# Silu and sigmoid by ScalarE's own functions, table sets chosen by hand, and no drains on TensorE, in a two-layer hybrid decoder step

## What was changed

Silu and sigmoid are one ScalarE instruction each, read straight from the bank (in the convolution from SBUF); ScalarE releases the bank, and VectorE's sums, reciprocals and products for them are gone. ScalarE loads its table sets by explicit instructions: one set has Exp and Ln, another Silu, another the sigmoid. TensorE no longer drains after a unit: the loads of the ring wait for the bank that got the unit's last product, and in the expert loop for semaphores on the last matmul of gate, up and down. The down matrix of a phase's first expert is asked for ahead of the loop. The mixing scratch of the second gate has two buffers instead of one.

```diff
@@ TensorE
-            def done(name):
-                W.drain().then_inc(slot_used[ring_slot(name)[0]], 1)
...
-                    done(name)
+                    last_product(name, (g - 1) % 2, ("qk", g - 1))
...
                         for k in range(KD):
                             last = W.matmul(bk[which], xsT[:, s, k, :], w[:, k, :], start=(k == 0), stop=(k == KD - 1))
-                        if which == 0:
-                            last.then_inc(slot_used[MOE_SLOT[0]], 1)
-                    last.then_inc(gate_up, 1)
-                    W.drain().then_inc(slot_used[MOE_SLOT[1]], 1)
+                        last.then_inc((gate_done, gate_up)[which], 1)
...
                     last.then_inc(down_ok, 1)
-                    W.drain().then_inc(slot_used[MOE_SLOT[2]], 1)
@@ the loads of the ring
+        def last_product(name, bank, key):
+            plan["last", name] = (bank, key)
+        def slot_read(eng, no):
+            bank, key = plan.get(("last", UNITS[no][0]), (0, None))
+            banks[bank].wait(eng, key)
...
-                    sp.wait_ge(slot_used[s], n + 1)
+                    if n:
+                        slot_read(sp, UNIT_NO[name] - RING)
...
-                    sp.wait_ge(slot_used[MOE_SLOT[which]], j + (PHASE_USES[which] + 1))
+                    if isinstance(j, int) and j == 0:
+                        slot_read(sp, len(UNITS) - RING + which)
+                    else:
+                        sp.wait_ge((gate_done, gate_up, down_ok)[which], j)
...
                     pair(first, expert(first))
+                    load_expert(2, expert(first), first)
@@ ScalarE
+            LOG_EXP, SILU, SIGMOID = "natural_log_exp_and_others", "silu_and_others", "sigmoid_and_others"
+            functions = a.preload_act_table_set
+            functions(LOG_EXP)
...
+                    functions(SILU)
                     banks[1].wait(act, ("rg", t))
                     if t >= 2:
-                        banks[1].wait_freed(act, ("rg", t - 2))
+                        signal("gated").wait(act, t - 2)
                     lo = odd_at(t)
-                    signal("erg").mark(a.activation(erg[lo:lo + n, t % 2, :], bk[1][lo:lo + n, :], ACT.Exp, scale=-1.0), t)
+                    banks[1].release(a.activation(rgs[0:n, t % 2, :], bk[1][lo:lo + n, :], ACT.Silu), ("rg", t))
+                    functions(LOG_EXP)
                     rsq(("gn", t), n, gvar, gln, grs)
...
+                functions(SILU)
                 for g in range(NCT + 1):
...
-                        if g >= 3:
-                            signal("conv").wait(act, g - 3)
-                        signal("ce").mark(a.activation(ce[:, (g - 1) % 2, :], cb_[:, (g - 1) % 2, :], ACT.Exp, scale=-1.0), g - 1)
+                        k, c = g - 1, cb_[:, (g - 1) % 2, :]
...
+                        if k < 9:
+                            last = a.activation(conv[:, k, :], c, ACT.Silu)
+                        else:
+                            a.activation(conv[0:64, 9, :], c[0:64], ACT.Silu)
+                            last = a.activation(conv[64:128, 10, :], c[64:128], ACT.Silu)
+                        signal("conv").mark(last, k)
+                    if g in (3, 5, NCT):
+                        functions(LOG_EXP)
...
+                    if g in (3, 5):
+                        functions(SILU)
...
                     for r in range(4):
                         segs(r)
+                    functions(SILU)
+                    if t == SAMPLE:
+                        signal("out_ssmp").wait(act, "out")
                     for h in range(2):
                         banks[h].wait(act, ("z", t, h))
-                        if t:
-                            banks[h].wait_freed(act, ("z", t - 1, h))
                         lo = h * odd_at(t)
-                        signal("ez").mark(a.activation(ez[lo:lo + n, 512 * h:512 * h + 512], bk[h][lo:lo + n, :], ACT.Exp, scale=-1.0), (t, h))
+                        banks[h].release(a.activation(zs[0:n, 512 * h:512 * h + 512], bk[h][lo:lo + n, :], ACT.Silu), ("z", t, h))
+                    functions(LOG_EXP)
...
+                functions(SIGMOID)
                 for g in range(32):
...
-                    banks[g % 2].release(a.activation(ge[:, g % 2, :], bk[g % 2][:, 0:HALF], ACT.Exp, scale=-1.0), ("gate", g))
+                    banks[g % 2].release(a.activation(ge[:, g % 2, :], bk[g % 2][:, 0:HALF], ACT.Sigmoid), ("gate", g))
+                functions(LOG_EXP)
...
+                functions(SILU)
                 act.sem_inc(out_ok, 2)
...
-                    a.activation(fe, bk[0], ACT.Exp, scale=-1.0).then_inc(sig_e, 1)
+                    a.activation(fe, bk[0], ACT.Silu).then_inc(sig_e, 1)
@@ VectorE, the expert tile (rg, z, the convolution and the gates lose their sum, reciprocal and product likewise)
                 def act_tile(s, j):
-                    dve.sem_clear(moe_chain)
                     dve.wait_ge(sig_e, j + 1)
-                    ts(fe, fe, 1.0, None, ALU.add).then_inc(moe_chain, 1)
-                    dve.wait_ge(moe_chain, 1)
-                    v.reciprocal(fe, fe).then_inc(moe_chain, 1)
-                    dve.wait_ge(moe_chain, 2)
                     if not isinstance(j, int) or j > 1:
                         dve.wait_ge(act_T, j - 1)
-                    tt(fa[:, s, :], bk[0], fe, ALU.mult).then_inc(moe_chain, 1)
-                    dve.wait_ge(moe_chain, 3)
-                    tt(fa[:, s, :], fa[:, s, :], bk[1], ALU.mult).then_inc(acted, 1)
+                    tt(fa[:, s, :], fe, bk[1], ALU.mult).then_inc(acted, 1)
```

More of the change, by code:

```diff
@@ L298, in build @@
         T = Carve(arena, tmp0, ARENA)
-        vt, rgs, erg, ktok, sc = T(2, RET_W), T(2, RET_W), T(2, RET_W), T(2, RET_W), T(2, RET_W)
+        vt, rgs, ktok, sc = T(2, RET_W), T(2, RET_W), T(2, RET_W), T(2, RET_W)
         ret_o, ret_c, ret_q = T(RET_W), T(RET_W), T(RET_W)
@@ L306, in build @@
         xr = T(2, CONV_K - 1 + SEQ + DEC_B * (DEC_S + 3))
-        cb_, ce = T(2, TOK), T(2, TOK)
+        cb_ = T(2, TOK)
         T = Carve(arena, tmp0 + 8 * P_SSD, ARENA)
@@ L314, in build @@
         dtx = ud.rearrange("p a b -> p (a b)")
-        ge, mix2 = xs[:, 0:2 * HALF].rearrange("p (a b) -> p a b", a=2), xdt[:, 0:HALF]
+        ge, mix2 = (x[:, 0:2 * HALF].rearrange("p (a b) -> p a b", a=2) for x in (xs, xdt))
         T = Carve(arena, tmp0, ARENA)
@@ L347, in build @@
         slot_loaded = [sem(f"slot_loaded{i}") for i in range(RING)]
-        slot_used = [sem(f"slot_used{i}") for i in range(RING)]
         engines_done, layer_cleared, aside = sem("engines_done"), sem("layer_cleared"), sem("aside")
@@ L359, in build @@
         out_stored = [sem(f"out_stored{s}") for s in range(2)]
+        gate_done = sem("gate_done")
         x_T, x_Tc, gate_up, sig_e, acted, act_T, act_Tc, down_ok, out_ok = (
@@ L362, in build @@
                              "down_done", "out_copied"))
-        moe_chain = sem("moe_chain")
         LATE = ("slots", "dve_step", "rows_ready", "combined", "next_sq", "next_var", "next_ln", "next_rs")
-        loop_sems = xrow_in + out_stored + [x_T, x_Tc, gate_up, sig_e, acted, act_T, act_Tc, down_ok, out_ok, moe_chain]
+        loop_sems = xrow_in + out_stored + [x_T, x_Tc, gate_done, gate_up, sig_e, acted, act_T, act_Tc, down_ok, out_ok]
         block = ctx.enter_context(nc.Block())
@@ L384, in need_unit @@
             pe.wait_ge(slot_loaded[s], 16 * (n + 1))
-        def unit_done(ins, name):
-            ins.then_inc(slot_used[ring_slot(name)[0]], 1)
+        def last_product(name, bank, key):
[3 more added lines that the diff above has]
+            banks[bank].wait(eng, key)
         def win(name):
@@ L405, in _ @@
             with sp.Fori(0, DEPTH) as L:
-                for s in range(RING):
-                    sp.sem_inc(slot_used[s], 1)
                 def unit(name):
                     s, n = ring_slot(name)
-                    sp.wait_ge(slot_used[s], n + 1)
+                    if n:
+                        slot_read(sp, UNIT_NO[name] - RING)
                     n = unit_rows(name) // P * UNITS[UNIT_NO[name]][2]
@@ L487, in load_tiles, with ahead @@
                     load_rows(first + 1, 1, first if first else None)
+                    def ahead(j, s, e, e_next, last=False):
+                        pair(j + 1, e_next)
+                        if not last:
+                            load_rows(j + 2, s, j + 1)
+                        if not isinstance(j, int) or j > first:
+                            load_expert(2, e, j)
                     if first == 0:
-                        with sp.Fori(0, (count - 2) // 2) as t2:
+                        for s in range(2):
+                            ahead(s, s, s, s + 1)
+                        with sp.Fori(0, (count - 4) // 2) as t2:
                             for s in range(2):
[L491 to L495, removed]
-                    else:
[L497 to L503, removed]
```

(77 more changed lines are left out.)

## The program it belongs to

```python
proj = rmsnorm(x, ln1_g) @ w_in                      # q k v rg z xbc dt g_ret g_ssd
on = groupnorm(retention(rotary(q), rotary(k), v)) * ret_gn_g
ret_y = (silu(rg) * on) @ w_ret_out
conv = silu(causal_conv4(xbc) + conv_b)              # 1280 channels
xs, bm, cm = split(conv)
dt = softplus(dt_raw + dt_bias)
y = ssd(xs, dt, bm, cm, -exp(a_log)) + d_skip * xs
ssd_y = (rmsnorm_2_groups(y * silu(z)) * ssd_norm_g) @ w_ssd_out
m = sigmoid(g_ret) * ret_y + sigmoid(g_ssd) * ssd_y
x = x + m @ w_o
t = rmsnorm(x, ln2_g)                                # router: top group of 4, top 2 of its 4 experts
x = x + sum_over_2_experts(weight * ((silu(t @ w_gate[e]) * (t @ w_up[e])) @ w_down[e]))
```

## Where the time went without the edit

| what | value |
|---|---|
| time, median of 3 | 2511.21 us |
| the profiled execution, its own time | 2515.42 us |
| span of the profile | 2513.4 us, 20974 instructions |
| TensorE matmuls | 2190.6 us (87%), mean granted clock 0.92 |
| VectorE / ScalarE / GpSimd | 1129.3 / 395.5 / 190.1 us |
| reciprocal of the experts, 128x512, line 1647 | 32 of 3353 ns |
| reciprocal of the convolution, 128x576, line 1413 | 20 of 3753 ns |
| reciprocal of the gates, 128x288, line 1526 | 64 of 1953 ns |
| chain that ended last | PE 48%, issue 19%, DVE 13%, PEld 11%, DMA 3%, ACT 2%, POOL 2% |
| DMA | 379.82 MB, mean 151 GB/s |

### One profiled run, no edit

The page is one execution under the profiler, slowest core; times in us unless marked ns, Lnnn a source line. Parts: engine busy times, 40 slices in busy tenths (PEclk is TensorE's granted clock), DMA queues, the critical chain, the costliest instruction groups (busy, mean ns, idle before and its releaser), DMA issues.

```text
span 2513.4 us, 20974 instructions
## 1 busy us (share of the span) xinstructions
PE 2190.6 (87%) x7874; PEld 1291.4 (51%) x7874; DVE 1129.3 (45%) x1701; ACT 395.5 (16%) x861; POOL 190.1 (8%) x208
## 2 busy tenths in 40 slices
PE   6989898899994799999289898989999938999981
PEld 5656654577752344444066475545777424444430
DVE  3476967644323222332234778766443232232223
ACT  2211232200011000101112122331000210010011
POOL 0420022100001000000100101210000010000001
PEclk9998988799997899999699898888999969999995
DMA  6842100112112588887350121010131036888863
GB/s 248 246 131 101 70 1 8 81 51 101 67 67 95 219 320 319 320 321 267 126 217 34 78 78 70 0 55 34 58 127 67 34 126 259 319 314 323 320 242 131
DMA packets 44587, 379.82 MB, mean 151 GB/s; under 512 B 4838, under 2 KB 5094, under 8 KB 26316
## 3 DMA queue, kind: packets, MB, share of 16 engines
q1 hardware_dynamic: 30028, 326.13, 34.9%
q0 software_dynamic: 9856, 35.66, 4.6%
q10 hardware_dynamic: 4608, 16.78, 1.6%
HBM read 319.29 MB, written 59.26 MB: 151 GB/s over the span
## 4 chain that ended last, share of the span: by engine, by line
PE 48%; issue 19%; DVE 13%; PEld 11%; DMA 3%; ACT 2%; POOL 2%; PEldq 1%; POOLq 0%; SPq 0%; DVEq 0%; ACTq 0%
PE psum L561 23%; PE psum L572 12%; PEld psum L927 7%; PEld psum L941 3%; DVE arena L1413 3%; DVE arena L1403 2%; PE psum L755 2%; PE psum L551 2%; PE psum L927 1%; PE psum L583 1%; PE psum L741 1%; PE psum L801 1%; PEld psum L915 1%; PE psum L941 1%; PEldq L943 1%
## 5 line engine op out<-in xcount | busy, mean ns | idle before, releaser
L561 PE MATMUL psum<-arena,ring 128*128 128x288 f32 x2944 | 731.5, 411 | 2.6 <-issue 1.1
L561 PEld LDWEIGHTS psum<-arena,ring 128*128 128x128 f32 x2944 | 563.1, 192 | 169.0 <-issue 13.6
L927 PE MATMUL psum<-ring,arena 128*128 128x512 f32 x1024 | 454.3, 602 | 3.3 <-DVE arena L1660 2.8
L572 PE MATMUL psum<-ring,arena 128*128 128x512 f32 x768 | 337.4, 595 | 2.6 <-DVE arena L1534 2.6
L927 PEld LDWEIGHTS psum<-ring,arena 128*128 128x128 f32 x1024 | 195.3, 193 | 241.7 <-issue 238.1
L941 PE MATMUL psum<-ring,arena 128*128 128x512 f32 x512 | 229.6, 602 | 16.8 <-DMA ring<-in_w_down 16.3
L572 PEld LDWEIGHTS psum<-ring,arena 128*128 128x128 f32 x768 | 144.3, 191 | 183.6 <-issue 183.6
L1645 DVE TENSOR_SCALAR arena<-arena 128x512 f32<-128x512 f32 x32 | 13.6, 426 | 498.4 <-ACT arena L1165 498.4
L941 PEld LDWEIGHTS psum<-ring,arena 128*128 128x128 f32 x512 | 96.5, 194 | 128.5 <-issue 128.5
L551 PE MATMUL psum<-const,arena 128*128 128x128 f32 (+4 forms) x512 | 74.7, 295 | 97.0 <-DVE arena L1257 65.1
L1526 DVE RECIPROCAL arena<-arena 128x288 f32<-128x288 f32 x64 | 125.0, 1953 | 2.2
(11 more groups left out here) (260 smaller groups left out, 1868.1 us busy)
## 6 DMA issues: line engine op xcount, KB each, us to landing
ring<-in_w_dense SPq DMA_DIRECT2D x32, 2048.0 KB, 7.9
ring<-in_w_gate SPq DMA_DIRECT2D x32, 2048.0 KB, 7.7
ring<-in_w_up SPq DMA_DIRECT2D x32, 2048.0 KB, 7.6
ring<-in_w_down SPq DMA_DIRECT2D x32, 2048.0 KB, 8.6
arena<-slot_in SPq DMA_DIRECT2D x32, 512.0 KB, 8.3
slot_out<-arena ACTq DMA_DIRECT2D x32, 512.0 KB, 8.1
slot_in<-zero POOLq DMA_DIRECT2D x24, 512.0 KB, 11.7
out<-arena SPq DMA_DIRECT2D x5, 2048.0 KB, 6.3
```

The source lines that it names most:

```text
L561: last = W.matmul(b.ap[:, 0:HALF], w[:, k, cc * P:cc * P + P], rhs[:, k, half * HALF:(half + 1) * HALF], start=(k == 0), stop=(k == lhs_k ...
L572: last = W.matmul(b.ap[0:rows(t), :], src[:, k, tok(t)], win(name)[:, k, :], start=(k == 0), stop=(k == KD - 1))
L927: last = W.matmul(bk[which], xsT[:, s, k, :], w[:, k, :], start=(k == 0), stop=(k == KD - 1))
```

## On the chip

Faster: a run takes 4.7% less time than it did.

The changed kernel takes 2393.77 us (median of 4, 2386.74 to 2397.69); the kernel before took 2512.44 us beside it. The ratio is 0.9528, with a 95% interval of 0.9499 to 0.9556: about 119 us less.

The account below looks back on a forecast made before the run. TensorE's rows cover 87% of the span, so only gaps in its work and its clock can give time. Terms of 50, 9, 18, 52 and 8 us total 137 us, so about 2374 us, range 2330 to 2425.

Parts of the forecast that it names:

- The expert tiles: Expert loop: two drains cost about 1.75 us of each 23.2 us tile; some 30 of 32 tiles gain, 50 us.
- VectorE under the down matmuls: Expert loop: sum, Silu and products lay behind the down matmuls, so the drains are what ends a tile later.
- The rival in which DMA holds the tile at 22.5 us: Expert loop, likeliest smaller gain: DMA holds tiles at 22.5 us or more, time near 2410 us; no separate chance given.
- The first expert tiles: First tile of each layer, without matmuls to hide it: saves reciprocal, sum and product, 4.5 us a layer, 9 us.
- Dense drains: Dense stages: about 16 drains a layer at an estimated 0.6 us, 18 us.
- Convolution and SSD: Convolution and SSD chunks: the chain runs through reciprocals and table loads; 9 and 12 us a layer to gain.
- The retention's reciprocals: Retention stage: 5 us a layer to gain, part of the 52 us taken with convolution and SSD.
- The gates: Gates stage: no term of its own; VectorE's reciprocals in general were said to run mostly under matmuls.
- Table loads: Last norms (retention, SSD, router, next layer): Ln and Exp in one set save two 1.28 us loads each, some 8 us.
- The rival in which hand-written loads lengthen the SSD chain: SSD chain: loads fall between exponentials, TensorE idles, clock drops, tiles stay 23.2 us; 2520 us, chance of slower 0.02.

## Review

### Why the prediction was right, and which of its terms were not

The forecast was 2374 us, the measured time 2393.8 us: faster, as said, and inside the range. The drains, the first expert tiles and the table loads were rightly named as causes. The cause given for the SSD chunks was wrong, and most sizes were off. That the total came within 20 us is in part luck, as terms that were too large (drains, convolution with SSD) and too small (first tiles, table loads) offset each other.

**The main cause.** The kernel got 119 us faster because three things that had kept TensorE waiting went, and each was measured. Without TensorE's drains alone the kernel before takes 48.2 us less (put back into the changed kernel, they cost 41.8 us). ScalarE's own Silu and sigmoid bring 49.5 us more, about half of it from the convolution, where the reciprocals had made VectorE the slower engine (put back there alone, they cost 24.2 us). The table sets chosen by hand bring 22.1 us more.

**The expert tiles, mis-sized.** The forecast charged each drain with the whole gap in front of the next weight load, 1.17 and 1.07 us against 0.24, 1.75 us a tile and 50 us in all. It missed that without a drain only the first of the next loads runs ahead, and the others wait for the running matmul: they start 0.43 us later. Taking that from both gaps leaves about 0.9 us; measured are 275.6 us for 12 tiles with the drains put back and 263.0 without, 1.05 us a tile. The expert stages got about 32 us from it, not 50. The page "TensorE: Matmul & The Clock Gate" of the Trainium skill, section "Architectural detail: the array is 16× 32×32, not 1× 128×128", says that TensorE can pull weight loads ahead of matmuls in flight. The trace agrees, with a single load ahead in each of these places, 0.43 us before its matmul.

**VectorE under the down matmuls, right.** With VectorE's sum, reciprocal and products for the experts put back alone, and with them kept while only the drains went, the twelve tiles take 263.0 us, as in the changed kernel. The rival in which DMA holds the tile at 22.5 us did not come: the share went from 0.86 to 0.91 and the rate from 319 to 335 GB/s while the tile fell to 21.9 us, with TensorE busy without a gap.

**The first expert tiles, too small.** Forecast were 9 us for both layers; the experts' reciprocals put back alone cost 13.6 us. The 4.4 us of VectorE work per layer were right. What was left out is the clock: with the reciprocal TensorE waits 6.55 us instead of about 2 in the first tile of layer 2 and then runs about 6.6 us at 0.50 of the full clock. Over the first two tiles the granted clock is 0.87 with the wait and 0.96 without.

**Dense drains, too large.** About 0.6 us each and 18 us were forecast. With all drains put back, about 10 us of the 41.8 fall outside the expert stages (an estimate). The stage of gates and branches took 448.3 us with its 16 drains and 444.8 without, 0.2 us each.

**Convolution and SSD, wrong split and too large.** The forecast gave the convolution 9 us a layer and the SSD chunks 12, 42 us in all, the latter for the reciprocals and table loads in their own chain. The convolution's reciprocals put back alone cost 24.2 us in both layers, those of z, the SSD chunks' own (67.0 us of VectorE work), 0.9 us. The SSD stage did get 12.7 us a layer shorter, near the 12, but mostly for another reason: it had begun behind a late convolution, as VectorE needed 9.3 us a channel tile where TensorE's products took 7.76. The table loads' share in both stages is 6 us between single executions, not clear of their scatter. The retention's reciprocals were not put back alone; its stage is 7.8 us shorter between the kernel before without drains and the changed kernel with automatic table loads, against the 10 forecast.

**The gates, right by silence.** No term was given to the 64 reciprocals of the gates (125 us busy), and the stage takes 222.4 us in layer 2 with them and without.

**Table loads, too small.** Forecast were 8 us beyond those counted in the convolution, SSD and retention terms; measured are 22.1 us against loads put in automatically. Between single executions, which lie 32.9 us apart in all, the largest gains are retention (9.8 us), w_o with the router (7.6), the SSD chunks (4.5), the first expert tiles (3.0) and the layer's end. The two figures do not measure quite the same: Silu by itself adds table switches (105 loads placed automatically, 71 in the kernel before, 61 placed by hand), so that the functions' 49.5 us are net of loads that the hand-placed sets then remove. The rival in which hand-written loads lengthen the SSD chain did not come; that stage went from 374.8 to 349.4 us.

**What stays open.** Drains 41.8, convolution 24.2, experts 13.6, z 0.9, tables 22.1 and the retention's 7.8 us sum to 110 of 119 us. The last 9 us were not isolated; single runs of the changed kernel spread over 11 us (2386.7 to 2397.7 us), so the runs cannot settle a rest of this size.

### What to carry to other kernels

Price a busy engine's removed work by the stage in which it falls behind, not by its busy sum: 516 us of VectorE work went, and the reciprocals of the gates and of z, 192 us, were worth nothing that the runs could measure, while the 75 us of the convolution gave 24. A drain cost less here than the gap it left before the next weight load (0.5 us against 1.1), since part of that gap would be spent waiting for the last matmul anyway; still, a semaphore on the last matmul released the ring's slots as well and cost no time that shows. When Silu replaces Exp and a reciprocal, choose the table sets in the same step, with Ln and Exp in one set and each load ahead of its data's wait.

### What the runs showed of the hardware

A table load occupied ScalarE for its 1.28 us and no more. Timeline of the changed kernel in the convolution:

```profile
1403.65 0.70 ACT L1075 ACTIVATE arena<-arena 128x576 f32<-128x576 f32 x1
...
1404.36 1.28 ACT L1082 ACT_TABLE_LOAD   x1
...
1405.66 0.22 ACT L1085 ACTIVATE small<-small 128x16 f32<-128x16 f32 x1
```

The load starts 0.01 us after the function before it ended, and the next function 1.30 us after the load began. The page "ScalarE: Activation LUTs" of the Trainium skill, section "What ACT_TABLE_LOAD costs", gives 1283 ns for the load, which the trace matches, and a further 1380 ns of draining, 2.66 us in total for a switch. Here the trace differs, with 1.30 us, and it decides. The same page, section "Table sets: the hidden batching unit", says that one set holds both Exp and Ln. The trace agrees: the loads of 1.28 us ahead of Ln and between Ln and Exp are gone.

The clock moves with the waits. From the mean granted clock, 0.920 of 2513.4 us and 0.933 of 2384.9 us, the time at the lower of the two levels (1.2 instead of 2.4 GHz) is estimated at 2 x 0.080 x 2513.4 = 402 us before and 2 x 0.067 x 2384.9 = 320 us after. It also moves between executions of the same code. The SSD window of layer 2 in the run with the experts' reciprocals, to be held against 176.30 us at 0.85 in the changed kernel:

```profile
1469.40:1650.80 181.40, 168.64 (x661) 91.41 (x659) 74.48 (x130) 62.15 (x153) 41.47 (x33) 0.82 0.08 32
```

The code of this stage and of the one before it is the same in both; what set off the difference is not shown.
